# A diffusion block on 8 cores: the ConvFFN's boundary row kept from the first half of the grid

## What was changed

The first half computes row 31 of the up-projection anyway. Now SyncE stores it from U to a DRAM tensor with two transfers a chunk, behind the 16 copies UT<-U, and the evictions of the next chunk wait for these stores too. In the second half the ninth part of each chunk is gone; SyncE loads the row from DRAM into U with two transfers, issued for chunk s + 1 behind the copies PB<-P of chunk s - 1, and the copies UT<-U of a chunk wait until its two loads have landed. The normalised row that the second half used (HAL, its eight activations, its store and its place in h2_s) is gone. The padded length of a parity plane grows from 561 to 562 elements.

```diff
--- before.py
+++ after.py
@@ -91,7 +91,8 @@
     y_s = nc.dram_tensor("y_s", [8, 128, 4, 512], BF16, kind="Internal").ap()
     gate_s = nc.dram_tensor("gate_s", [8, 8, 128, 2, 512], F32, kind="Internal").ap()
     r_s = nc.dram_tensor("r_s", [8, 128, 4096], BF16, kind="Internal").ap()
-    h2_s = nc.dram_tensor("h2_s", [128, 8, 2112], BF16, kind="Internal").ap()
+    keep_s = nc.dram_tensor("keep_s", [22, 128, 2, 2, 32], BF16, kind="Internal").ap()
+    h2_s = nc.dram_tensor("h2_s", [128, 8, 2048], BF16, kind="Internal").ap()
     z1_s = nc.dram_tensor("z1_s", [32, 128, 512], BF16, kind="Internal").ap()
     x1_s = nc.dram_tensor("x1_s", [NTOK, D], F32, kind="Internal").ap()
 
...
@@ -1264,8 +1264,6 @@
                         dst = H2[:, kc, 0:2048].rearrange("p (r c i j) -> p i r c j", r=2, c=2, i=16)[:, n]
                     else:
                         dst = HST[n // 4 % 2][:, kc].rearrange("p (r c) (i j) -> p i r c j", r=2, i=4)[:, n % 4]
-                    if n == 15:
-                        e.activation(out=HAL[:, kc, :].rearrange("p (c j) -> p c j", c=2), in_=pairs[:, 1], func=AF.Identity, bias=bc, scale=sc)
                     if n == 16:
                         e.activation(out=H2[:, kc, 2048:2112].rearrange("p (c j) -> p c j", c=2), in_=pairs[:, 0], func=AF.Identity, bias=bc, scale=sc)
                     ins = e.activation(out=dst, in_=pairs, func=AF.Identity, bias=bc, scale=sc)
...
@@ -1342,15 +1337,14 @@
...
-    PL = 17 * 33
+    PL = 17 * 33 + 1
     RGP = 4
-    need("h2_in w0 w1 w2 w3 w4 w5 w6 w7 u_pad u_mm u_act u_dve u_dma v_dg v_mm v_gelu v_p p_dma0 p_dma1 d_mm d_og d_x1 o_sum o_rms o_rcp o_out")
+    need("h2_in w0 w1 w2 w3 w4 w5 w6 w7 u_pad u_keep u_back u_mm u_act u_dve u_dma v_dg v_mm v_gelu v_p p_dma0 p_dma1 d_mm d_og d_x1 o_sum o_rms o_rcp o_out")
...
@@ -1386,8 +1380,11 @@
     def down_banks(u):
         return [4 * (u % 2) + j for j in range(4)]
 
+    def u_parts(s):
+        return 9 if s < 22 else 8
+
     def u_use(s, k):
-        return 9 * s + k
+        return 9 * s + k if s < 22 else 9 * 22 + 8 * (s - 22) + k
 
     def u_done(q, use):
 
@@ -1403,16 +1400,15 @@
         bank = ps[use % 4]
         q.wait_ge("u_mm", use + 1)
         q.wait_ge("u_dma", 256 * s)
+        q.wait_ge("u_keep", 32 * min(s, 22))
         q.wait_ge("u_pad", 1 if half == 0 else 2)
         if k < 8:
             wi, ch = k // 4, k % 4
             rp, cp = ch // 2, ch % 2
-            dst = U[:, wi, 2 * (1 - rp) + 1 - cp, :].rearrange("p (i j) -> p i j", j=33)[:, rp:rp + 16, cp:cp + 32]
+            dst = U[:, wi, 2 * (1 - rp) + 1 - cp, 0:17 * 33].rearrange("p (i j) -> p i j", j=33)[:, rp:rp + 16, cp:cp + 32]
             return copy(dst, bank[:].rearrange("p (i j) -> p i j", j=32))
-        r = 16 if half == 0 else 0
-        pr = 1 if half == 0 else 0
         for cp in range(2):
-            dst = U[:, :, 2 * pr + 1 - cp, 33 * r + cp:33 * r + cp + 32]
+            dst = U[:, :, 3 - cp, 33 * 16 + cp:33 * 16 + cp + 32]
             ins = copy(dst, bank[:, 0:128].rearrange("p (w c j) -> p w c j", w=2, c=2)[:, :, cp, :])
         return ins
 
@@ -1458,14 +1454,26 @@
             e.dma_start(out=WDP[slot][:, 0:nc_, :], in_=wd_s[u % 2][:, 4 * g:4 * g + nc_, :]).then_inc(*inc(f"w{slot}", 16))
 
         def turn_u(s):
-            for k in range(9):
+            for k in range(u_parts(s)):
                 u_done(q, u_use(s, k))
+            if s >= 22:
+                q.wait_ge("u_back", 32 * (s - 21))
             q.wait_ge("v_mm", 8 * (s - 1))
             if s == 22:
                 down_over(q)
             for g in range(4):
                 for p in range(4):
                     e.dma_start(out=UT[s % 2][32 * p:32 * p + 32, :, g, :], in_=U[32 * g:32 * g + 32, :, p, :]).then_inc(*inc("u_dma", 16))
+            if s < 22:
+                for cp in range(2):
+                    e.dma_start(out=keep_s[s][:, :, cp], in_=U[:, :, 1 - cp, 33 * 16 + cp:33 * 16 + cp + 32]).then_inc(*inc("u_keep", 16))
+
+        def turn_back(s):
+            q.wait_ge("u_keep", 32 * 22)
+            q.wait_ge("u_dma", 256 * s)
+            q.wait_ge("u_pad", 2)
+            for cp in range(2):
+                e.dma_start(out=U[:, :, 1 - cp, cp:cp + 32], in_=keep_s[s - 22][:, :, cp]).then_inc(*inc("u_back", 16))
 
         def turn_p(s):
             c = s % 22
@@ -1484,25 +1492,29 @@
                 if c % 2 == 1 and c < 21:
                     for wi in range(2):
                         up_panel(half, c // 2 + 1, wi)
+                if s == 22:
+                    turn_back(s)
                 turn_u(s)
                 if c > 0:
                     turn_p(s - 1)
+                if 22 <= s < 43:
+                    turn_back(s + 1)
             for g in range(4):
                 down_panel(half, 0, g)
             turn_p(22 * half + 21)
-            q.wait_ge("u_mm", u_use(22 * half + 21, 8) + 1)
+            q.wait_ge("u_mm", u_use(22 * half + 22, 0))
             for u in range(8):
                 for g in range(4 if u == 0 else 0, 6):
                     down_panel(half, u, g)
                 if half == 0:
-                    e.dma_start(out=H2[:, u, :], in_=h2_s[:, u, :]).then_inc(*inc("h2_in", 16))
+                    e.dma_start(out=H2[:, u, 0:2048], in_=h2_s[:, u, :]).then_inc(*inc("h2_in", 16))
 
     def pe_g(q):
         e = q.e
 
         def up(s):
             half, c = s // 22, s % 22
-            for k in range(9):
+            for k in range(u_parts(s)):
                 use = u_use(s, k)
                 if use >= 4:
                     u_done(q, use - 4)
...
```

More of the change, by code:

```diff
@@ L188, in build_program @@
     need("mw0 mw1 wax waf mwl wlx wly wlf0 wlf1 wlr0 wlr1 gates cv_w3 cv_wu cv_wd taps "
-         "x1st0 x1st1 x1st2 x1st3 x1st4 x1st5 hst0 hst1 hal xr0 xr1 xr2 xr3 xr4 os0 os1 os2 os3 os4", soft=True)
+         "x1st0 x1st1 x1st2 x1st3 x1st4 x1st5 hst0 hst1 xr0 xr1 xr2 xr3 xr4 os0 os1 os2 os3 os4", soft=True)
     need("consts zxpad ctx xa0 xa1 zf_st0 zf_st1 zf_st2")
@@ L1153, in build_program @@
     HST = [al(f"HST{i}", [128, 8, 4, 128], BF16) for i in range(2)]
-    HAL = al("HAL", [128, 8, 64], BF16)
     x_q = x_d.rearrange("(q p) d -> q p d", p=128)
@@ L1334, in pool_b @@
             store(n)
-            if n == 18:
-                q.wait_ge("b_ev", 32)
-                e.dma_start(out=h2_s[:, :, 2048:2112], in_=HAL[:]).then_inc(*inc("hal", 16))
             if n >= 21 and n % 4 == 1:
@@ L1344, in pool_b @@
             q.wait_ge(f"hst{i}", 128)
-        q.wait_ge("hal", 16)
     stage(pe_b, act_b, dve_b, pool_b, sp_b)
@@ L1430, in build_program @@
         for i_ in range(22):
-            place(("up", half_, i_ // 2, i_ % 2), i_ % 4, ("u_mm", u_use(22 * half_ + 2 * (i_ // 2) + 1, 8) + 1))
+            place(("up", half_, i_ // 2, i_ % 2), i_ % 4, ("u_mm", u_use(22 * half_ + 2 * (i_ // 2) + 2, 0)))
         for i_ in range(48):
@@ L1534, in conv @@
                     q.wait_ge("v_gelu" if wi == 0 else "v_p", n + 1)
-                    ut = UT[s % 2][:, wi, g, :].rearrange("p (i j) -> p i j", j=33)
+                    ut = UT[s % 2][:, wi, g, 0:17 * 33].rearrange("p (i j) -> p i j", j=33)
                     for nb in range(4):
@@ L1547, in down @@
             if u == 0:
-                for k in range(9):
+                for k in range(u_parts(22 * half + 21)):
                     u_done(q, u_use(22 * half + 21, k))
```

## The computation

```python
def conv_ffn(h, rows, w_up, conv_w, conv_b, w_down):
    b, n, _ = h.shape
    u = (h @ w_up).reshape(b, rows, n // rows, 2 * D_FF)     # D_FF = 2816
    u = dwconv2d(u, conv_w, conv_b).reshape(b, n, 2 * D_FF)  # 3x3, zero padding
    gate, val = jnp.split(u, 2, axis=-1)
    return (jax.nn.gelu(gate) * val) @ w_down

x = x + g2 * conv_ffn(modulate(x, norm2_g[l], sh2, sc2), rows, ffn_w_up[l], ffn_conv_w[l], ffn_conv_b[l], ffn_w_down[l])
```

## Where the time went without the edit

| what | value |
|---|---|
| time, median of 3 runs | 2770.18 us (2766.84 to 3039.99) |
| time of the profiled execution | 2782.41 us |
| its span, slowest core (core 6) | 2780.9 us (cores: 2726.2 to 2780.9) |
| TensorE busy | 2370.3 us, 85% |
| VectorE, ScalarE, GpSimd busy | 49%, 41%, 26% |
| TensorE busy from 2150 to 2350 us (chunks of the second half) | 194.37 of 200 us, granted clock 1.00 |
| chain of waits, whole span: SyncE's queue, TensorE | 27%, 16% |

### One profiled run, no edit

The page is one execution under the profiler, slowest core; times in us unless marked ns, Lnnn a source line. Parts: engine busy times, 40 slices in busy tenths (PEclk is TensorE's granted clock), DMA queues, the critical chain, the costliest instruction groups (busy, mean ns, idle before and its releaser), DMA issues. The chain is left out here.

```text
span 2780.9 us, 37324 instructions; the slowest of 8 cores (2726.2 to 2780.9 us)
## 1 busy us (share of the span) xinstructions
PE 2370.3 (85%) x11736; PEld 1094.0 (39%) x11736; DVE 1368.2 (49%) x1785; ACT 1127.5 (41%) x1919; POOL 720.2 (26%) x577
## 2 busy tenths in 40 slices
PE   0784598899988854999969999998998999999896
PEld 0441333334433321455424444443443444444342
DVE  0774757887888782777712222221333222222143
ACT  0775867776777770445522222221112222222011
POOL 0000024422334210222333333331123333333022
PEclk9896899988899986999979999999999999999998
DMA  9436298999956438888633434344973434343684
GB/s 171 137 122 178 65 175 130 130 118 147 136 114 108 94 65 260 270 260 255 223 105 91 105 94 106 93 104 113 311 261 90 106 93 107 91 104 90 198 267 146
DMA packets 283342, 405.62 MB, mean 146 GB/s; under 512 B 72176, under 2 KB 204144, under 8 KB 283024
## 3 DMA queue, kind: packets, MB, share of 16 engines
q1 hardware_dynamic: 182448, 297.25, 37.7%
q0 software_dynamic: 99600, 102.85, 22.0%
q10 hardware_dynamic: 1104, 3.15, 0.4%
HBM read 285.23 MB, written 114.96 MB: 144 GB/s over the span
## 5 line engine op out<-in xcount | busy, mean ns | idle before, releaser
L1522 PE MATMUL ps<-H,rgn 128*128 128x512 bf16 (+1 forms) x3520 | 650.1, 345 | 62.5 <-ACT U L1586 26.7
L1687 POOL TENSOR_TENSOR DG<-I,FCQ 128x2048 bf16<-128x2048 bf16 x88 | 316.8, 3621 | 663.0 <-PE ps L1539 656.8
L1522 PEld LDWEIGHTS ps<-H,rgn 128*128 128x128 bf16 x3520 | 301.1, 98 | 420.9 <-issue 93.1
L1627 DVE CAST U<-ps 128x512 bf16<-128x512 f32 (+1 forms) x220 | 125.9, 597 | 550.7 <-PE ps L1522 310.1
L1586 ACT ACTIVATE U<-ps 128x512 bf16<-128x512 f32 (+1 forms) x220 | 109.9, 524 | 585.2 <-PE ps L1522 309.0
L1539 PE MATMUL ps<-UT,DG 128*128 128x512 bf16 x1408 | 324.8, 388 | 12.7 <-DMA UT<-U 12.4
L1668 DVE SCALAR_TENSOR_TENSOR P<-ps,FBQ,GTG 128x512 bf16<-128x512 f32 x176 | 132.0, 751 | 221.0 <-PE ps L1539 215.8
L1539 PEld LDWEIGHTS ps<-UT,DG 128*128 128x128 bf16 x1408 | 134.2, 98 | 183.1 <-issue 20.0
L1614 ACT ACTIVATE GTG<-ps,FBQ 128x512 f32<-128x512 f32 x176 | 120.9, 687 | 191.0 <-DVE P L1668 137.5
L1560 PE MATMUL ps<-rgn,PB 128*128 128x512 bf16 x704 | 157.8, 386 | 9.1 <-DMA rgn<-wd_s 9.1
L1560 PE MATMUL ps<-wdh,PB 128*128 128x512 bf16 x704 | 153.9, 379 | 0.0
(11 more groups left out here) (174 smaller groups left out, 3360.5 us busy)
## 6 DMA issues: line engine op xcount, KB each, us to landing
UT<-U SPq DMA_DIRECT2D x704, 70.1 KB, 2.1
gate_s<-GR SPq DMA_DIRECT2D x128, 256.0 KB, 8.8
GG<-gate_s SPq DMA_DIRECT2D x64, 512.0 KB, 6.0
rgn<-wu_s SPq DMA_DIRECT2D x44, 512.0 KB, 4.4
PB<-P SPq DMA_DIRECT2D x704, 32.0 KB, 1.9
rgn<-wd_s SPq DMA_DIRECT2D x40, 512.0 KB, 6.4
wdh<-wd_s SPq DMA_DIRECT2D x40, 512.0 KB, 6.2
XA<-x SPq DMA_DIRECT2D x8, 2048.0 KB, 10.3
```

The lines of the kernel that those rows point to most:

```text
L1522: ins = e.matmul(o, lhsT=w[:, kc, (c % 2) * 128:(c % 2) * 128 + 128], rhs=rhs, start=kc == 0, stop=kc == 7)
L1627: return e.tensor_copy(out=dst, in_=src)
L1687: e.tensor_tensor(out=DG[d % 3][:], in0=I32[:].unsqueeze(1).broadcast_to([128, 64, 32]), in1=FCQ[:, 2 * (s % 22) + wi, :].unsqueeze(2).bro ...
```

## Forecast, written ahead of the run

The prediction took SyncE's full issue queue as the bound. It added 29 us in the first half and 57 in the second, nothing for the halo: +86 us, giving 2856 us, range 2812 to 2900.

## Measured

Run time went up by 2.6%.

The kernel after takes 2839.98 us, the median of 4 runs (2834.47 to 3013.07), against 2768.51 us before: the ratio is 1.0258 with a 95% interval of 1.0226 to 1.0289, slower by 71 us. The profiled execution took 2842.69 us; its span is 2841.2 us on core 2, its slowest (2791.1 to 2841.2).

A forecast was written before the change was run, and what follows sets the result against it.

The forecast's parts named there:

- That SyncE and not TensorE sets the pace: In the second half's up-projection chunks, SyncE's issuing fills 21.4 of 21.6 us a period, so it has no room.
- The other side: Rival for the up-projection chunks: small transfers issue and land quickly, TensorE sets the pace, time within 2%, about 2790 us; chance 0.15.
- The first half, +29 us: First half's 22 chunks: two added store issues, 1.3 us a chunk, lengthen SyncE's round and the evictions' wait; 29 us.
- The second half, +57 us: Second half's 22 chunks: issuing two loads and awaiting their landing makes the period 24.2 us against 21.6; 57 us.
- the wait for the loads' landing: Second half: copies UT<-U wait about 2 us more a chunk for the loads, partly hidden by the panels' issue.
- issuing the loads: Second half: SyncE issues two loads a chunk directly ahead of the next chunk's copies, 1.3 us a chunk.
- the halo's matmuls gone: Second half: 16 fewer matmuls a chunk, about 0.5 us each chunk, 11 us in all, off the path while SyncE is full.
- The predicted 24.2 us a chunk: Second half's period after the change: 10.3 + 10.6 us of copies, 1.3 of load issues, 2.0 of waiting.

## Review

### Why the prediction was right

The main cause is that SyncE, which issues all transfers of the ConvFFN, had no room for more, and the change gave it two more a chunk in both halves; in the second half it also had to wait for two of them to land. The first half lost 34.1 us and the second 38.7. The cause is shown by two runs. With the same stores and loads issued by ScalarE's queue instead, at places where nobody waits for them, the kernel took 2768.79 us, 1.0003 of the time before. With every store issued twice by SyncE, the first half's chunks lost another 33.6 us, as much as the first pair had cost (33.4 us). Times of a half's 22 chunks are means over the eight cores of one profiled execution: 508.8 and 513.2 us before, 542.9 and 551.9 after.

**That SyncE and not TensorE sets the pace: right.** The prediction took this from a chain of waits that lay 69% in SyncE's two issue lines although TensorE was busy for 194 of 200 us, and from 21.4 us of issuing in a period of 21.6. The other side, that TensorE sets the pace and the time stays within 2%, did not come.

The Trainium skill says in "Perfetto Trace Analysis", section "What 'DMA-bound' means", that a kernel can be bound by the sequencer that issues DMAs, seen by its track being solid with DMA slices. This trace agrees: 16 copies in 10.3 us and 16 in 10.6, of a period of 21.6 us. Its section "DMA Optimizations" says that spreading DMAs over several issuing engines may then help, and the run with ScalarE's queue agrees: it gave back the 71 us.

**The first half, +29 us: 34.1 measured.** Two issues of 0.65 us a chunk were counted. From the first store to the next copy the trace shows 1.37 us a chunk, 30.1 us in 22 chunks. Beside that, SyncE waited longer for a chunk's last evictions before it could issue the copies UT<-U: on core 2, before (1420 to 1900 us) and after (1420 to 1940 us),

```profile
SPq L33 <- DVE U L1627: 7.5, 5, 3.8
SPq L33 <- ACT U L1586: 3.7, 2, 2.1
```

```profile
SPq L33 <- DVE U L1639: 12.4, 11, 3.8
SPq L33 <- ACT U L1598: 3.3, 2, 1.7
```

that is 11.2 and 15.7 us; over the whole stage, its first chunk included, 30.5 and 33.8 us in the mean of the eight cores. These 3 to 4 us are about what is missing. What makes the evictions later was not parted: they wait for the stores' landing, and TensorE's clock was lower (last section).

**The second half, +57 us: 38.7 measured. Here the sum was off by most, in a size and not in the mechanism.** The mis-sized term is the wait for the loads' landing, put at 28 us and measured at 13.2. The runs split the 38.7 us so:

| term | predicted | measured | by |
|---|---|---|---|
| issuing the loads | 29 us | 29.9 | loads issued in the middle of PB<-P (538.7) against no transfers at all (508.8) |
| waiting for their landing | 28 (57 less the 29) | 13.2 | loads ahead of the copies UT<-U, as in the kernel after (551.9), against in the middle of PB<-P (538.7) |
| the halo's matmuls gone | 0 | -4.4 | no transfers (508.8) against before (513.2) |
| sum | 57 | 38.7 | |

The landing was put at 2.0 us a chunk, 44 us, less what the sum left out of the old period of 21.6 us (the panels' 0.5 us and a gap of 0.2). The landing itself is that long (2.2 us), but most of it passes while something else goes on. The second load's own issue takes the first 0.6 us. In every second chunk the two panels are issued inside it for 1.0 us, and 0.57 us of waiting was left in one such round. In one of the others SyncE stood from 2268.69 to 2270.47, but the chunk's last eviction, for which it waits as well, ended only at 2268.95, so 1.5 us were the landing's. On the slowest core the trace has 10 such waits from 2150 to 2650 us, 12.6 us together, 1.26 us each; over the whole stage the eight cores have 12.0 to 17.5 us each, 14.7 in the mean. Of these, 13.2 us came back when the loads were moved ahead.

There was also a weakness in how the sum was built: its base, a period of 21.6 us, was read from one chunk. The stage as a whole ran at 513.2 / 22 = 23.3 us a chunk, its start and its last convolution included. The predicted 24.2 us a chunk would be 532 us; 551.9 was measured. Only because the same short copies stood on both sides of the difference did the difference come out near. Part of the closeness of the total is luck: the first half was put 5 us too low and the second 18 us too high.

**The halo's 11 us of TensorE work, held to be worth nothing: 4.4 us seen, within the scatter.** In the profiled executions the second half without transfers is 4.4 us shorter than before. Over all executions that enter the ratios the gain looks smaller: the mean span of the eight cores is 2744.7 us with the transfers on ScalarE's queue and 2746.6 before, though the first of these pays for the transfers too. It does not show in SyncE's waits for the last evictions of the second half, 42.9 us before and 43.2 without halo and transfers, in the mean of the eight cores. So "worth nothing" holds within what these runs can tell.

**The longer plane: rightly left out.** With the transfers gone and the plane kept at 562 elements, the first half took 509.5 us against 508.8.

### What to carry to other kernels

When one queue issues dozens of small transfers a round, read its issue time per round as an engine's busy time: here 32 copies at 0.65 us made 21 of 21.6 us, while the added transfers' bytes cost nothing that can be measured. To save 0.5 us of matmuls a chunk in one half, the change put two transfers of 16 KB a chunk into both; they cost 1.2 to 1.4 us of that queue a chunk, and no measurable time (a ratio of 1.0003) once an engine with idle gaps issued them. A load that the same queue will wait for should be issued with other issues between it and the wait; here eight copies in between gave back 13.2 us. What such a wait costs is the part of the landing behind which nothing else is waited for or issued, 13.2 us here and not 22 times 2.2.

### What the runs showed of the hardware

In the rows shown an issue on SyncE's queue takes 0.5 to 0.7 us, and not more for more bytes: 16 copies UT<-U of 70 KB mostly 10.3 us (0.64 each, up to 11.25 us, 0.70 each), two stores of 16 KB 1.26 us (0.63 each), two loads 1.24 us (0.62 each), two panels of 512 KB 1.02 us (0.51 each). On ScalarE's queue one load took 0.53 to 0.71 us, and UT<-U, issued by SyncE beside it, landed in 2.1 us as without it.

A wait of TensorE can cost more than its length. These windows of core 2, second half, kernel after (stretch, length, busy of PE, PEld, DVE, ACT, POOL with counts, granted clock, DMA share, GB/s) surround one of 3.4 us:

```profile
2249.60:2256.10 6.50, 6.49 (x31) 2.73 (x28) 0.51 (x1) 0.00 (x0) 6.03 (x2) 1.00 0.45 107
2256.10:2259.50 3.40, 0.00 (x0) 0.00 (x0) 0.79 (x2) 0.80 (x2) 0.00 (x0) 0.96 0.40 94
2259.50:2262.80 3.30, 3.25 (x9) 1.17 (x10) 0.50 (x1) 0.29 (x1) 0.00 (x0) 0.52 0.20 50
2262.80:2268.00 5.20, 5.20 (x26) 2.37 (x25) 0.69 (x1) 1.20 (x2) 0.00 (x0) 1.00 0.21 51
```

and the timeline of the same matmuls:

```profile
2249.02 7.07 PE L1534 MATMUL ps<-H,rgn 128*128 128x512 bf16 x32
2259.55 8.59 PE L1534 MATMUL ps<-H,rgn 128*128 128x512 bf16 x32 [3.46 <-ACT U L1598]
```

The wait is for a PSUM bank: the evictions waited for the last of 16 copies UT<-U, whose issue took 11.25 us in this round. After the wait the granted clock is 0.52, the lower of the two levels (1.2 of 2.4 GHz), for 3.3 us, and the 32 matmuls take 8.59 us where 7.07 is usual. They lie on the way to the next eviction and so to the next copies. Over whole stages, core 2, with the same instructions in both kernels, first the kernel after and then the one whose transfers ScalarE issues:

```profile
1402.00:1951.00 549.00, 495.69 (x2464) 219.61 (x2464) 129.06 (x198) 116.22 (x199) 160.12 (x46) 0.95 0.36 91
2105.00:2663.00 558.00, 487.05 (x2115) 209.66 (x2113) 135.70 (x192) 117.33 (x189) 165.97 (x60) 0.95 0.36 91
```

```profile
1389.00:1909.00 520.00, 483.80 (x2464) 217.31 (x2464) 129.12 (x198) 116.51 (x199) 160.26 (x46) 0.98 0.38 96
2063.00:2577.00 514.00, 471.47 (x2114) 205.92 (x2111) 135.96 (x192) 117.33 (x189) 166.15 (x60) 0.98 0.39 99
```

For the same matmuls TensorE is busy 12 and 16 us longer at a clock of 0.95 instead of 0.98 (the kernel before has 0.98 in both stages too). What of this reaches the end was not tested by a run of its own; it may be a part of the 3 to 4 us that the first half lost beyond its 30.1 us of issuing. The Trainium skill, "TensorE: Matmul & The Clock Gate", section "HAM oscillation — how this bites in real kernels", describes the same course for a kernel that waits for its DMAs: TensorE waits, is throttled to the lower clock, and starts the next piece of work cold. The windows above agree, with 0.52 behind a wait of 3.4 us, though the wait here is for a PSUM bank and not for an operand.
